# The halving sum of an index look-up on GpSimd, and fetched places a block later

**Trace summary.** The page is one execution under the profiler, slowest core; times in us unless marked ns, Lnnn a source line. Parts: engine busy times, 40 slices in busy tenths (PEclk is TensorE's granted clock), DMA queues, the critical chain, the costliest instruction groups (busy, mean ns, idle before and its releaser), DMA issues.

```text
span 3362.6 us, 52567 instructions
## 1 busy us (share of the span) xinstructions
PE 3030.4 (90%) x21380; PEld 2053.9 (61%) x21380; DVE 2441.7 (73%) x4401; ACT 816.0 (24%) x1158; POOL 1227.1 (36%) x867
## 2 busy tenths in 40 slices
PE   4999983899999088759999999999999999999995
PEld 2666652677778055536666666666666666666663
DVE  5323323289888688848888888888888888888886
ACT  4212212111121144323222222222222222222221
POOL 0000000222221000026666666666565555555563
PEclk8999995999999599979999999999999999999998
DMA  7210125576765389999899899999899989989983
GB/s 222 72 51 26 46 82 192 170 232 205 226 205 163 100 220 226 215 282 336 320 325 324 318 327 317 317 326 320 321 340 318 325 315 328 320 319 326 321 304 140
DMA packets 472882, 827.13 MB, mean 246 GB/s; under 512 B 242120, under 2 KB 270064, under 8 KB 469168
## 3 DMA queue, kind: packets, MB, share of 16 engines
q1 hardware_dynamic: 362048, 421.07, 38.8%
q0 software_dynamic: 110592, 402.70, 34.6%
HBM read 741.56 MB, written 83.30 MB: 245 GB/s over the span
## 4 chain that ended last, share of the span: by engine, by line
PE 52%; DMA 2%; DVE 1%; POOL 0%; SPq 0%; issue 0%; ACT 0%; DVEq 0%; POOLq 0%
PE experts_ps L1682 27%; PE experts_ps L1669 25%; DMA ahead_ut<-in_uT 1%; DVE ahead_room L1793 0%; POOL ahead_room L1760 0%; SPq L1616 0%; DMA ahead_room<-in_v_rows,experts_place 0%; DVE experts_ul L1773 0%; DVE ahead_room L1834 0%; ACT experts_uh L1702 0%; DVE experts_hl L1867 0%; DVE experts_hf L1859 0%; DVE experts_yg L1798 0%; DVE ahead_room L1810 0%; DVE experts_vl L1778 0%
## 5 line engine op out<-in xcount | busy, mean ns | idle before, releaser
L1754 POOL DMA_INDIRECT ahead_room<-in_u_rows,experts_place x384 | 561.9, 1463 | 361.8 <-DVE experts_dot L1793 273.1
L1669 PE MATMUL experts_ps<-ahead_xh,experts_uh 128*128 128x352 f16 x2048 | 642.1, 314 | 33.5 <-DVE experts_ul L1773 33.5
L1754 POOL DMA_INDIRECT ahead_room<-in_v_rows,experts_place x384 | 511.4, 1332 | 388.6 <-DVE experts_yg L1798 299.7
L1669 PE MATMUL experts_ps<-ahead_xl,experts_uh 128*128 128x352 f16 x2048 | 641.9, 313 | 0.0
L1682 PE MATMUL experts_ps<-experts_hh,experts_vh 128*128 128x352 f16 x2048 | 640.0, 313 | 2.1 <-DVE experts_vl L1778 2.1
L1669 PE MATMUL experts_ps<-ahead_xh,experts_ul 128*128 128x352 f16 x2048 | 641.9, 313 | 0.0
L1682 PE MATMUL experts_ps<-experts_hl,experts_vh 128*128 128x352 f16 x2048 | 640.0, 313 | 0.0
L1682 PE MATMUL experts_ps<-experts_hh,experts_vl 128*128 128x352 f16 x2048 | 640.0, 313 | 0.0
L1798 DVE SCALAR_TENSOR_TENSOR experts_yg<-ahead_room,experts_hs,experts_yg 128x1024 f32<-128x1024 f32 x384 | 469.7, 1277 | 1.7 <-DMA ahead_room<-in_v_rows,experts_place 1.6
L1793 DVE CUSTOM_DVE_ANT_0 ahead_room<-ahead_room,experts_xg 128x1024 f32<-128x1024 f32 x384 | 450.1, 1219 | 17.3 <-DMA ahead_room<-in_u_rows,experts_place 17.2
L1726 ACT ACTIVATE experts_act_a<-experts_ps 128x704 f32<-128x704 f32 x128 | 96.9, 757 | 1290.4 <-PE experts_ps L1669 1290.4
(11 more groups left out here) (250 smaller groups left out, 4323.8 us busy)
## 6 DMA issues: line engine op xcount, KB each, us to landing
finish_wq<-in_wq SPq DMA_DIRECT2D x36, 2048.0 KB, 11.2
ahead_ut<-in_uT SPq DMA_DIRECT2D x128, 512.0 KB, 8.2
ahead_room<-in_v_slices SPq DMA_DIRECT2D x128, 512.0 KB, 6.7
experts_g<-scratch_g SPq DMA_DIRECT2D x128, 352.0 KB, 5.7
scratch_g<-ahead_room SPq DMA_DIRECT2D x10, 4096.0 KB
project_piece<-in_w_in SPq DMA_DIRECT2D x30, 512.0 KB, 4.9
scratch_z<-project_gates SPq DMA_DIRECT2D x9, 1024.0 KB, 4.5
finish_gates<-scratch_z SPq DMA_DIRECT2D x9, 1024.0 KB
```

The source lines that it names most:

```text
L1669: mm = pe.matmul(ps[:, 2 * (e % 2) + c, 0:CH], w[:, e % 2, k, :], x[:, k, c * CH:(c + 1) * CH], start=k == 0 and j == 0, stop=k == KT - 1 ...
L1754: pool.indirect_dma_start(fetched[:, slot], None, u_rows if q < HALF else v_rows, bass.IndirectOffsetOnAxis(ap=place[:, b, k:k + 1], axis= ...
```

**Starting point.**

| what | value |
|---|---|
| time, median of 3 runs | 3366.58 us (3365.78 to 3367.41) |
| the profiled execution's own time | 3364.36 us |
| its span | 3362.6 us |
| PE busy | 3030.4 us, 90% |
| DVE busy | 2441.7 us, 73% |
| ACT busy | 816.0 us, 24% |
| POOL busy | 1227.1 us, 36% |
| query matmuls on line 927, first and last start | 625.6 us and 1090.0 us |

**Reference program.**

```python
def block(xb):                                  # 128 tokens
    q = (xb @ wq).reshape(PEER_BLOCK, PEER_HEADS, 2, PEER_DHALF)
    s = jnp.einsum('thcd,hcnd->thcn', q, subkeys)
    sv, si = lax.top_k(s, PEER_TOPK)
    cand = (sv[:, :, 0, :, None] + sv[:, :, 1, None, :]).reshape(PEER_BLOCK, PEER_HEADS, PEER_TOPK * PEER_TOPK)
    fv, fi = lax.top_k(cand, PEER_TOPK)
    i1 = jnp.take_along_axis(si[:, :, 0], fi // PEER_TOPK, axis=-1)
    i2 = jnp.take_along_axis(si[:, :, 1], fi % PEER_TOPK, axis=-1)
    e = i1 * N_KEYS + i2
    g = jax.nn.softmax(fv, axis=-1)
    a = jax.nn.gelu(jnp.einsum('thkd,td->thk', u_tab[e], xb))
    return jnp.einsum('thk,thkd->td', (g * a).astype(v_tab.dtype), v_tab[e])
```

**Modification.** The three halvings and the last add of the look-up leave DVE for a new function `find` on POOL, which runs for block n-1 after the normalization of block n+1 and before `low_x1`. DVE signals `matched` when the products are there, and POOL signals `found_ready`. The places of a fetched block (n below 3) move to a function `places`, which DVE runs for block n-1 after the pairs of block n. The store of the picks waits for `found_ready` as well as `picked`; the store of the places still waits for `places_ready`.

```diff
--- before.py
+++ after.py
@@ -786,6 +786,7 @@
         o_read, var_ready, center_ready, standard = (s.sem(k) for k in ("o_read", "var_ready", "center_ready", "standard"))
         x1_ready, x1T_full, x1T_read, xl_ready = (s.sem(k) for k in ("x1_ready", "x1T_full", "x1T_read", "xl_ready"))
         q_full, q_read, s_full, s_read, sc_used = (s.sem(k) for k in ("q_full", "q_read", "s_full", "s_read", "sc_used"))
+        matched, found_ready = s.sem("matched"), s.sem("found_ready")
         exp_in, exp_out, picked, places_ready = (s.sem(k) for k in ("exp_in", "exp_out", "picked", "places_ready"))
         x1_stored, xT_stored = s.sem("x1_stored"), s.sem("xT_stored")
         picks_stored = s.sem("picks_stored")
@@ -841,6 +842,7 @@
 
                 def store_picks(n):
                     sp.wait_ge(picked, n + 1)
+                    sp.wait_ge(found_ready, n + 1)
                     if n < GB:
                         sp.dma_start(a.gate[:, n], pick[:, 2].rearrange("p h k -> p (h k)")).then_inc(picks_stored, 16)
                         sp.wait_ge(places_ready, n + 1)
@@ -1063,6 +1065,18 @@
                     pool.wait_ge(y_high, n + 1)
                     pool.tensor_tensor(yl[:], yt[:, n % 2], yh[:], ALU.subtract).then_inc(y_ready, 1)
 
+                def find(n):
+
+                    pool.wait_ge(matched, n + 1)
+                    if n > 0:
+                        pool.wait_ge(picks_stored, picks_by(n))
+                    found = match[:].rearrange("p c h k i -> p (c h k) i")
+                    for w in (8, 4, 2):
+                        pool.tensor_tensor(found[:, :, 0:w], found[:, :, 0:w], found[:, :, w:2 * w], ALU.add)
+                        pool.drain()
+                    pool.tensor_tensor(pick[:, 0:2].rearrange("p c h k -> p (c h k)"), found[:, :, 0], found[:, :, 1], ALU.add)
+                    pool.drain().then_inc(found_ready, 1)
+
                 def low_x1(n):
                     pool.wait_ge(x1T_read, n + 1)
                     if n > 0:
@@ -1081,9 +1095,13 @@
                         if n + 2 <= LAST:
                             low_y(n + 2)
                         normalize(n + 1)
+                    if n > 0:
+                        find(n - 1)
+                    if n != LAST:
                         low_x1(n + 1)
 
                 in_order(body)
+                find(LAST)
 
             @block.vector
             def _(dve):
@@ -1184,6 +1202,8 @@
                     dve.tensor_tensor(twice[:, 0], doubled(octet), doubled(last[:]), ALU.add)
                     dve.tensor_tensor(twice[:, 1], doubled(within), doubled(second[:]), ALU.add)
                     dve.drain()
+                    if n > 0:
+                        dve.wait_ge(found_ready, n)
                     ranks = iota16[:].rearrange("p (i b) -> p i b", b=2).unsqueeze(1)
                     dve.tensor_tensor(match[:].rearrange("p c h k (i b) -> p (c h k) i b", b=2),
                                       twice[:].rearrange("p c h k b -> p (c h k) b").unsqueeze(2).broadcast_to([P, 2 * HK, 8, 2]),
@@ -1191,12 +1211,7 @@
                     dve.drain()
                     dve.tensor_tensor(match[:].rearrange("p c h k i -> p (c h) k i"), match[:].rearrange("p c h k i -> p (c h) k i"),
                                       sif[:].rearrange("p c h i -> p (c h) i").unsqueeze(2).broadcast_to([P, 2 * PH, TOPK, TOPK]), ALU.mult)
-                    dve.drain()
-                    found = match[:].rearrange("p c h k i -> p (c h k) i")
-                    for w in (8, 4, 2):
-                        dve.tensor_tensor(found[:, :, 0:w], found[:, :, 0:w], found[:, :, w:2 * w], ALU.add)
-                        dve.drain()
-                    dve.tensor_tensor(pick[:, 0:2].rearrange("p c h k -> p (c h k)"), found[:, :, 0], found[:, :, 1], ALU.add)
+                    dve.drain().then_inc(matched, 1)
                     dve.wait_ge(exp_out, n + 1)
                     dve.tensor_reduce(gsum[:], pick[:, 2], X, ALU.add)
                     dve.drain()
@@ -1204,7 +1219,11 @@
                     dve.drain()
                     dve.tensor_tensor(pick[:, 2], pick[:, 2], gsum[:].unsqueeze(2).broadcast_to([P, PH, TOPK]), ALU.mult)
                     dve.drain().then_inc(picked, 1)
+
+                def places(n):
+
                     if n < GB:
+                        dve.wait_ge(found_ready, n + 1)
                         dve.scalar_tensor_tensor(place_f[:], pick[:, 0].rearrange("p h k -> p (h k)"), float(KEYS),
                                                  pick[:, 1].rearrange("p h k -> p (h k)"), ALU.mult, ALU.add)
                         dve.drain()
@@ -1234,6 +1253,8 @@
                     keys(n, 2)
                     keys(n, 3)
                     pairs(n)
+                    if n > 0:
+                        places(n - 1)
 
                 in_order(body)
                 choices(range(0, PH))
```

**Outcome.** The edit cost 2.0% of the run time.

The changed kernel takes 3435.24 us (median of 4 runs, 3433.57 to 3440.05), beside 3366.99 us for the kernel before on the same chip (3365.78 to 3370.52). The ratio is 1.0202, with a 95% interval from 1.019 to 1.0215: 68 us slower. The profiled execution is the slowest of the four (3440.05 us), so its trace shows 75.7 us more than that of before.

What follows compares the result with a forecast made beforehand. The prediction took PE to set the pace, with query weight loads held behind SP's store. 3366.6 + 16 + 42 + 4 + 2 = 3431 us; it predicted 3430 us, 3405 to 3452 in 8 cases of 10.

Steps and rivals of the forecast that it cites:

- DVE's saved time: Middle of the finish stage: the 3.4 us that leave DVE in each block buy nothing, since PE sets the pace.
- Three long waits: Fetched blocks: the next query weight load waits behind the store of places, landing 14 us late three times, 42 us.
- Four shorter waits: Four blocks: the next query weight load waits behind the picks' store for POOL's sum, landing 4 us late, 16 us.
- The second load of a pair: Query weights: both loads of a block go out together, the second 0 to 2 us too late, some 4 us in all.
- The stage's end: End of finish stage: DVE saves 3.4 us in the block before, the last sum waits for POOL, 5 us; 2 us net.

**Why the prediction was right.**

The forecast was 3430 us, 3405 to 3452, slower; the kernel took 3435.24 us beside 3366.99 us. The main cause of the loss is the order of the program of SP, which issues the transfers: the loads of the next block's query weights (2 MB each) stand behind the store of the look-up's results, and the change made that store wait for an event that comes later than the moment at which the loads could go. With the two loads issued ahead of that store, and all else of the change kept, the kernel took 3367.51 us beside 3368.49 us before, a ratio of 0.9999.

- **That DVE's saved time buys nothing** was right. PE sets the pace of a block, and the 3.4 us that each look-up saves DVE became waits for PE: with the loads put first DVE waited 29.2 us in a stretch of 5.3 blocks in which it had waited 10.4 us.
- **Three long waits, taken as 14 us each, 42 in all**, for the blocks whose loads stand behind the store of places (the rows to be fetched later) that are made only after the choice of the next block's pairs. They were 12.76, 14.30 and 12.78 us, 39.8 in all. With the late places alone, and the sum left on DVE, the kernel took 41.7 us more than before.
- **Four shorter waits, taken as 4 us each, 16 in all**, for the blocks whose loads wait for the halving sum on POOL. They were 2.39, 3.09, 2.99 and 12.45 us, 20.9 in all, of which 2.0 were no loss, since the last block had waited as long for ACT before. The first three are shorter, for the most part because the sum on POOL took 8.1 us and not the 9.5 that were estimated. The last one is longer because ahead of the other blocks' queries PE has products of a later block to do, 10.4 us of them, and ahead of the last block's it has none: it comes to them right after the transposes, and the load has that much less time to land in. To take one block for all four was the step that failed here. With the sum on POOL for the last six blocks alone the kernel took 22.2 us more than before.
- **The second load of a pair, 4 us**, cost nothing: no second quarter of queries waited behind it.
- **A term was missing.** The wait itself slows what follows. Windows of the changed kernel's query matmuls (stretch, us, PE and weight loads busy with their counts, mean granted clock as a share of full speed, share of the DMA engines, GB/s) show a long wait, the queries right behind it and the next ones, another long wait and its queries, and the queries behind the three short waits:

```profile
core 0: us, PE busy (x) PEld busy (x), PEclk, DMA share, GB/s
736.65:749.41 12.76, 0.00 (x0) 0.00 (x0) 0.69 0.76 224
749.41:759.50 10.09, 9.94 (x64) 9.93 (x64) 0.71 0.87 269
760.36:767.67 7.31, 7.31 (x64) 7.12 (x64) 1.00 1.02 372
807.20:821.49 14.29, 0.00 (x0) 0.03 (x1) 0.59 0.75 224
821.49:831.46 9.97, 9.97 (x64) 9.78 (x64) 0.73 0.77 237
950.71:958.09 7.38, 7.38 (x64) 7.19 (x64) 1.00 0.93 307
1008.72:1018.93 10.21, 10.21 (x64) 10.02 (x64) 0.71 0.69 219
1069.46:1078.38 8.92, 8.92 (x64) 8.72 (x64) 0.82 0.76 242
```

In the long waits the mean granted clock is 0.69 and 0.59, so PE falls from the upper of its two levels (2.4 GHz) to the lower (1.2 GHz); the queries behind have a mean clock of 0.71 and 0.73 and take 10.1 and 10.0 us where 7.31 are usual, and the next are at 1.00 again. What it costs does not go by the length of the wait: behind 2.39 us the clock stayed at 1.00 and the queries took 7.38 us, behind 3.09 us they took 10.21, as much as behind the long waits. The clock accounts for all of the slowing: 7.31 us at full speed make 10.3 us at 0.71, 10.0 at 0.73 and 8.9 at 0.82. All 2304 matmuls of the queries took 13.0 us longer than before. The Trainium skill says in "TensorE: Matmul & The Clock Gate", part 1, that PE's clock is halved when it has been idle and comes back once it has been busy for a while. The trace agrees for the long waits, with 0.59 in one of them and 1.00 in the second queries behind the other.
- **The stage's end, 2 us lost** (3.4 us saved on DVE, 5 lost on POOL): with the loads put first, 49.1 us passed between the last scores and the next stage's first PE work, and 46.8 before, 2.3 us more. The size is right, its parts are not: counted from the last scores, the last look-up's products were ready 0.7 us sooner and not 3.4, and its store went out 3.2 us later. In the changed kernel as it is, 46.0 us passed; its last block had been waiting for weights, so that DVE had less left to do behind the last scores, but that this is the reason was not tested.

So the forecast sum (64 us) and the measured loss (68 us) agree, but partly by luck: 9 us of terms that did not come (2 of the long waits, 4 of the second loads, 3 of the stage's end) stood against 16 us that were not seen (13 of slower queries, 3 of the last block's wait). With them the sum is 71 us. The profiled execution, the slowest of four, shows 72.7 us from the first query to the last score; the median lies 4.8 us below this execution.

**What to carry to other kernels.**

When a result is made later, look at the queue that sends it: everything behind its store, in the same engine's program, is made later too. Here a load left 0.37 us after the store that had held it, and 22.7 us after the queries that freed its buffer had ended (738.41 and 715.69). A store that waits belongs behind the loads that are already free to go, above all behind those that the bounding engine will ask for next. And before work is moved off an engine, see whether that engine is waited for: here DVE's 3.4 us in each block gained nothing, even with the loads in the better order (3367.51 us beside 3368.49).

**What had not been expected of the hardware.**

A small operation on DVE can be held by one on POOL. The last step of the softmax (128x128, two inputs from SBUF) takes 0.29 us in seven of nine blocks, but 3.57 and 3.56 us in the last two, where POOL's first halving starts just before it. The timeline of the kernel with the loads put first, in the last block:

```profile
1122.30 7.27 POOL L1076 TENSOR_TENSOR finish_match<-finish_match 128x2048 f16<-128x2048 f16 x3 [34.67 <-DVEq L1215]
...
1122.67 0.20 DVE L1219 RECIPROCAL finish_gsum<-finish_gsum 128x8 f32<-128x8 f32 x1
...
1122.95 3.56 DVE L1221 TENSOR_TENSOR finish_pick<-finish_pick,finish_gsum 128x128 f32<-128x128 f32 x1
```

The reciprocal, with one input, takes its usual 0.20 us while POOL adds; the first of POOL's three additions is the one of 2048 elements. The two-input multiply takes 3.56 us and ends at 1126.51, when POOL's first addition of 2048 elements (4.08 us at most) is over, at about 1126.4. The Trainium skill says in "GPSIMD Engine Reference", section 8, that GpSimd shares its SBUF interfaces with VectorE and contends with its instructions that have two SBUF inputs. This row agrees, with 3.56 us beside 0.29. In the other seven blocks DVE's multiply comes long before POOL's sum. Here it cost nothing, since the end of the sum at 1130.36 is what the last store waits for.

The kernel before had shown the same, on a larger operation, the multiply of the matches by the key lists:

```profile
862.29 3.87 POOL L1064 TENSOR_TENSOR finish_yl<-finish_yt,finish_yh 128x1024 f16<-128x1024 f32 x1 [12.06 <-ACT finish_yh L976]
...
864.25 4.06 DVE L1192 TENSOR_TENSOR finish_match<-finish_match,finish_sif 128x4096 f16<-128x4096 f16 x1
```

It takes 4.06 us in the six blocks where POOL's subtraction on line 1064 runs as it starts, and 2.29 us in the three where POOL does not run beside it.

The same halving sum took 8.1 us on POOL and 3.4 us on DVE: on POOL it was 2.4 times as long.
